# Finer modulation rows, interleaved scores, moved tables and paired heads in a hybrid decoder layer

### Which function is being tuned?

```python
shift, scale, gate = split(silu(c) @ mix_mod_w + mix_mod_b)      # "modulation rows"
h = rmsnorm(x, pre_g) * (1 + scale) + shift
proj = h @ w_in                          # q, k, v, indexer, u (S5), gq, gk, gv, gr, gates
# A: sparse attention: score = sum_h iw[h] * relu(iq[h] . ik); the 128 best keys of each query; softmax; @ v
# B: S5: x_t = A x_(t-1) + B u_t (complex, diagonal); y = Re(C x) + d * u; gelu; GLU
# C: gated linear attention in chunks of 64, rmsnorm, * silu(gr)
merged = sum_i sigmoid(gl_i) * (y_i @ w_branch_i)
x = x + gate * rmsnorm(merged @ w_out, post_g)
shift, scale, gate = split(silu(c) @ ffn_mod_w + ffn_mod_b)
h = rmsnorm(x, ffn_pre_g) * (1 + scale) + shift
u = causal_conv3(h @ w_up); g, v = split(u)
x = x + gate * rmsnorm((gelu(g) * v) @ w_down, ffn_post_g)
```

### What was edited?

- Front: the two halves of each modulation quarter are multiplied apart (`mod_row`), with blocks of u between them; S5's b rows are issued ahead of u's second panel.
- VectorE's first table of inputs (`inputs_table(0)`) comes ahead of the last quarter of h, and the second one behind it.
- The first five index scores are added between the doublings of the phases.
- The output tables `w2` move from `r3` into the region of u, their inputs get places of their own, and `skip` is made earlier. The linear attention's tiles move from `r3` to `r2` and others. So `r3` (places 14 and 15) is filled with the first two gate panels right behind the first value panel.
- Attention: both heads of a pair get their minima, then the fillers, then the scalings of the same pair; the two halves of the GLU product are apart, one ahead of the product with v.
- The last gate row (for the FFN) is spread and copied later.

The diff, cut to its core:

```diff
@@ -98,11 +98,11 @@
-FIRST_PLACES = (9, 4, 6, 3, 0, 5, 7, 8, 1, 2)
-MORE_PLACES = (10, 11, 12, 13, 14, 15)
+FIRST_PLACES = (14, 15, 9, 4, 6, 3, 0, 5, 7, 8, 1, 2)
+MORE_PLACES = (10, 11, 13, 12)
 PLACES = len(FIRST_PLACES) + len(MORE_PLACES)
-BEHIND_TOKENS, BEHIND_MIXERS = range(4, 10), range(10, 14)
-BEHIND_KEYS, BEHIND_FIRST_HALF = 9, (4, 6, 3)
+BEHIND_TOKENS, BEHIND_MIXERS = range(4, 10), (10, 11, 13)
+BEHIND_FRONT, BEHIND_KEYS, BEHIND_FIRST_HALF = (14, 15), 9, (4, 6, 3)
...
         toep = r2.rearrange("p (g j q) -> p g j q", g=SG, j=L)
-        w2 = [r3[:, 2048 * i:2048 * i + 2048].rearrange("p (g j q) -> p g j q", g=GP, j=L) for i in range(2)]
+        w2 = [r_u[:, 2048 * i:2048 * i + 2048].rearrange("p (g j q) -> p g j q", g=GP, j=L) for i in range(2)]
...
         cneg = r_u[:, 2560:2816].rearrange("p (g q) -> p g q", g=GP)
+        cT_again = r_tmp[:, 1536:2048].rearrange("p (c g q) -> p c g q", c=2, g=GP)
+        cneg_again = qtok[:, 0:256].rearrange("p (g q) -> p g q", g=GP)
...
         yback = tiles(r_s5[:, 512:1024], NB)
-        gT = tiles(r_u[:, 3584:4096], NB)
+        gT = tiles(r_ph[:, 1024:1536], NB)
...
         gq = tiles(r_s5[:, 2304:2560], 2)
-        sprev = r3[:, 0:512].rearrange("p (a c e) -> p a c e", a=2, c=2)
+        sprev = r2[:, 1024:1536].rearrange("p (a c e) -> p a c e", a=2, c=2)
         lastp = stat[:, 48:64].rearrange("p (a c) -> p a c", a=2)
-        gatt = tiles(r3[:, 2048:2560], GH)
-        keep, osq, og = r_tmp[:, 1024:1536], r3[:, 3072:3584], r3[:, 3584:4096]
-        e2 = tiles(r3[:, 2560:2816], 2)
+        gatt = tiles(r2[:, 1536:2048], GH)
+        keep, osq, og = r_tmp[:, 1024:1536], r2[:, 0:512], r2[:, 512:1024]
+        e2 = tiles(r_s5[:, 2048:2304], 2)
         gv = tiles(r1[:, 0:2048], NT)
         ktok = tiles(r1[:, 2048:3072], NT)
...
             for m in range(2, 6):
                 mod_load(m)
             sp.wait_ge(gemv_used, 1)
+            sp.dma_start(brow, s5_b).then_inc(b_here, 16)
             load(PAN["u"] + 1)
-            sp.dma_start(brow, s5_b).then_inc(b_here, 16)
             mod_load(6)
             sp.wait_ge(gemv_used, 2)
...
                 wanted, at = LATE[n], LATE_AT[n]
                 if LATE_BEFORE[n] is not None:
                     late_free(sp, LATE[LATE_BEFORE[n]])
+                elif at in BEHIND_FRONT:
+                    sp.wait_ge(gemv_used, MODS - 1)
                 elif at == BEHIND_KEYS:
...
                     dst = dst.rearrange("p (c n) -> p c n", c=2)
                 sp.dma_start(dst, src).then_inc(panel_in[at], 16)
+            EARLY_LATE = len(BEHIND_FRONT) + 1
             for p in EARLY[4:]:
                 if BEFORE[p] is None:
                     sp.wait_ge(state_ready, 2)
                 else:
                     panel_free(sp, BEFORE[p])
                 if p == PAN["q"]:
-                    for n in range(1, 1 + len(BEHIND_FIRST_HALF)):
+                    for n in range(EARLY_LATE, EARLY_LATE + len(BEHIND_FIRST_HALF)):
                         late_load(n)
                 load(p)
+                if p == PAN["v"]:
+                    for n in range(len(BEHIND_FRONT)):
+                        late_load(n)
                 if p == PAN["f5"] + 1:
-                    sp.dma_start(cT, s5_c).then_inc(c_here, 16)
+                    sp.dma_start(cT_again, s5_c).then_inc(c_here, 16)
                     sp.dma_start(gr_places[0], panels[PAN["gr"]]).then_inc(gr_in[0], 16)
                 elif p == PAN["gv"] + 1:
                     panel_free(sp, PAN["gkq"] + 1)
                     sp.dma_start(gr_places[1], panels[PAN["gr"] + 1]).then_inc(gr_in[1], 16)
-                    late_load(0)
-            for n in range(1 + len(BEHIND_FIRST_HALF), len(LATE)):
+                    late_load(EARLY_LATE - 1)
+            for n in range(EARLY_LATE + len(BEHIND_FIRST_HALF), len(LATE)):
                 late_load(n)
             sp.wait_ge(y_out_ready, 1)
...
             side_copied(pool, SIDE["yT"])
-            pool.memset(r3[:, 2048:2560], 0.0).then_inc(g_zero, 1)
             for j in range(L):
                 pool.dma_start(y_dram[:, :, j, :].rearrange("g p m -> p g m"),
                                yblk[SP_ * j:SP_ * j + SP_, :, :]).then_inc(y_store, 16)
             pool.wait_ge(y_store, 16 * L)
             pool.dma_start(yback, y_dram.rearrange("(a g) p j m -> (g p) a (j m)", a=NB)).then_inc(y_in, 16)
+            pool.wait_ge(g_dec, 3)
+            pool.wait_ge(f_tail, 1)
+            pool.memset(r2[:, 1536:2048], 0.0).then_inc(g_zero, 1)
             pool.wait_ge(g_ready, NB)
             pool.dma_start(r_s5[:, 0:1024].rearrange("p (i n) -> p i n", i=2), rows_in).then_inc(rows_here, 16)
...
             gates_copy(0, grow_mix, BW)
             gates_copy(1, grow_h, HW)
-            gates_copy(2, grow_ffn, BW)
             acc_copy(ACC["mT"], m_own.rearrange("p q c t -> p (q c t)"))
             def squares(first, *blocks):
...
             act.wait_ge(x1_ready, 2)
             act.wait_ge(y_sq, 2)
             squares(20, x1, x1_h)
+            gates_copy(2, grow_ffn, BW)
             root(20, 1, 2)
             act.wait_ge(fmod_ready, 1)
...
             t = [r_tmp[:, 256 * i:256 * i + 256].rearrange("p (g q) -> p g q", g=GP) for i in range(4)]
             cmul(bb[:, 0], bb[:, 1], *f, brow[:, 0], brow[:, 1], t)
             st.settle()
-            mod_quarter(3)
-            h_lows(3)
             acc_read(dve, ACC["x"] + NK - 1)
             dve.wait_ge(s5_back, L)
             t = r_tmp.rearrange("p (g i q) -> p g i q", g=GP, i=L)
             powers = [backwards[:, cc].unsqueeze(3).broadcast_to([P, GP, L, SP_]) for cc in range(2)]
             inputs = [bb[:, cc].unsqueeze(2).broadcast_to([P, GP, L, SP_]) for cc in range(2)]
-            for cc, last in ((0, ALU.subtract), (1, ALU.add)):
+            def inputs_table(cc):
                 st.do(tt_(w1T[:, cc], powers[0], inputs[cc], ALU.mult))
                 st.do(tt_(t, powers[1], inputs[1 - cc], ALU.mult))
                 st.settle()
-                st.do(tt_(w1T[:, cc], w1T[:, cc], t, last))
+                st.do(tt_(w1T[:, cc], w1T[:, cc], t, (ALU.subtract, ALU.add)[cc]))
                 st.settle()
+            inputs_table(0)
+            mod_quarter(3)
+            h_lows(3)
+            inputs_table(1)
             dve.sem_inc(s5_tables, 1)
             dve.tensor_copy(h_own, hT[:, :, TILE:T]).then_inc(h_kept, 1)
...
                 st.settle()
                 src = (pc, ps)
             st.do(dve.tensor_copy(rho, mag.unsqueeze(2).broadcast_to([P, GP, NM])))
+            def score_sum(h):
+                if h == 0:
+                    side_copied(dve, SIDE["iw"])
+                side_copied(dve, SIDE["dots"] + h)
+                if h:
+                    dve.wait_ge(score_mul, h)
+                    stt(work[:, :], relu[:, h % 2], iw[:, h:h + 1], work[:, :], ALU.mult, ALU.add).then_inc(score_mul, 1)
+                else:
+                    ts(work[:, :], relu[:, h % 2], iw[:, h:h + 1], None, ALU.mult).then_inc(score_mul, 1)
             for m in (1, 2, 4, 8, 16, 32):
                 t = [r_tmp[:, 512 * i:512 * i + GP * m].rearrange("p (g m) -> p g m", g=GP) for i in range(4)]
...
                     st.do(tt_(pc, S[20], S[21], ALU.subtract))
                     st.do(ts(ps, S[22], 2.0, None, ALU.mult))
                 st.settle()
+                if m < 32:
+                    score_sum((1, 2, 4, 8, 16).index(m))
             st.do(dve.memset(rho[:, :, 0:1], 0.0))
...
                 st.do(tt_(ph[:, cc], ph[:, cc], vblk[:, :].unsqueeze(1).broadcast_to([P, GP, NM]), ALU.mult))
-            side_copied(dve, SIDE["iw"])
-            for h in range(HI):
-                side_copied(dve, SIDE["dots"] + h)
-                if h:
-                    dve.wait_ge(score_mul, h)
-                    stt(work[:, :], relu[:, h % 2], iw[:, h:h + 1], work[:, :], ALU.mult, ALU.add).then_inc(score_mul, 1)
-                else:
-                    ts(work[:, :], relu[:, h % 2], iw[:, h:h + 1], None, ALU.mult).then_inc(score_mul, 1)
+            for h in range(5, HI):
+                score_sum(h)
             dve.wait_ge(score_floor, 1)
             dve.wait_ge(score_mul, HI)
...
                 cmul(xst[:, 0, g, 1:], xst[:, 1, g, 1:], zst[:, 0, g], zst[:, 1, g], ph[:, 0, g], ph[:, 1, g], t)
                 st.settle()
+            for a in range(NB):
+                st.do(ts(skip[:, a].rearrange("p (j m) -> p j m", j=L), uP[:, a, :, NM - NMO:NM], col("s5_d", a), None,
+                         ALU.mult))
             st.do(dve.memset(r_ph[:, 0:1024], 0.0))
...
             st.settle()
             ts(mb, mb, -1.0, BIG, ALU.add, ALU.mult).then_inc(mask_ready, 1)
             dve.wait_ge(c_here, 32)
-            st.do(ts(cneg, cT[:, 1], -1.0, None, ALU.mult))
+            dve.wait_ge(ub_padded, 2)
+            st.do(ts(cneg_again, cT_again[:, 1], -1.0, None, ALU.mult))
             for four in range(2):
```

(82 more changed lines are left out.)

### What does the profiler show before the change?

One profiled execution on the slowest core, in us unless ns is written; L12 is line 12 of the kernel. 1 busy time (PEld: TensorE's weight loads), 2 busy tenths in 40 slices (PEclk: granted clock), 3 DMA queues, 4 the chain that ended last, 5 costly groups with the idle time before them and its releaser, 6 DMA issues.

```text
span 434.1 us, 6689 instructions; the slowest of 8 cores (426.4 to 434.1 us)
## 1 busy us (share of the span) xinstructions
PE 383.8 (88%) x2690; PEld 214.3 (49%) x2690; DVE 212.8 (49%) x500; ACT 165.4 (38%) x309; POOL 52.3 (12%) x69
## 2 busy tenths in 40 slices
PE   0629789999898999999999999979996799999994
PEld 0425556676566676777643444434432334334531
DVE  0732549899349999998016142050322300344641
ACT  3661833540345034041256516562121302434730
POOL 2000034340020022740050000000400000000000
PEclk9968999999698999999999999989999599999998
DMA  7999981599361288761899999973999999999801
GB/s 193 295 276 272 276 311 70 195 222 220 134 238 54 98 257 335 297 243 55 257 292 336 331 328 329 339 309 123 283 338 336 343 320 304 345 344 338 358 1 24
DMA packets 29039, 108.74 MB, mean 250 GB/s; under 512 B 2560, under 2 KB 10896, under 8 KB 22352
## 3 DMA queue, kind: packets, MB, share of 16 engines
q1 hardware_dynamic: 27504, 104.62, 73.8%
q0 software_dynamic: 1360, 3.54, 3.4%
q10 hardware_dynamic: 144, 0.15, 0.1%
HBM read 106.73 MB, written 1.57 MB: 249 GB/s over the span
## 4 chain that ended last, share of the span: by engine, by line
PE 67%; DMA 12%; DVE 9%; ACT 5%; SPq 4%; issue 2%; DVEq 0%; ACTq 0%
PE bank L1564 64%; DMA ring<-panels 9%; DMA wgate_sb<-wgate 3%; SPq L518 2%; PE bank L2135 1%; DVE ring_r L502 1%; PE bank L2060 1%; ACT highs_r L691 1%; ACT r_tmp L967 1%; SPq L511 1%; SPq L534 1%; PE bank L1698 1%; DVE r_ph L1061 0%; DVE r_tmp L1056 0%; ACT r_kv L691 0%
## 5 line engine op out<-in xcount | busy, mean ns | idle before, releaser
L1564 PE MATMUL bank<-h_hi_r,highs_r 128*128 128x512 f32 x80 | 34.8, 435 | 9.9 <-issue 7.2
L1539 DVE SCALAR_TENSOR_TENSOR r_tmp<-r_u,cols_sb,r_tmp 128x64 f32<-128x64 f32 x88 | 20.8, 282 | 28.7 <-ACT r_tmp L1026 27.2
L1564 PE MATMUL bank<-r,r_kv 128*32 128x256 f32 (+3 forms) x320 | 33.0, 414 | 0.6 <-ACT r_kv L691 0.6
L1564 PE MATMUL bank<-h_lo_r,highs_r 128*128 128x512 f32 x80 | 33.0, 413 | 0.0
L1564 PE MATMUL bank<-h_hi_r,ring_r 128*128 128x512 f32 x72 | 30.0, 417 | 0.0
L1564 PE MATMUL bank<-ring_r,h_hi_r 128*128 128x512 f32 (+1 forms) x68 | 26.3, 387 | 0.0
L1564 PEld LDWEIGHTS bank<-h_hi_r,highs_r 128*128 128x128 f32 x80 | 16.3, 203 | 18.7 <-issue 15.7
L691 ACT ACTIVATE r_ph<-bank 128x512 f32<-128x512 f32 (+2 forms) x21 | 10.4, 520 | 37.3 <-PE bank L1564 36.8
L1564 PE MATMUL bank<-ring,r_s 128*32 128x256 f32 (+2 forms) x160 | 24.3, 468 | 0.1
L1564 PEld LDWEIGHTS bank<-r,r_kv 128*32 128x32 f32 (+2 forms) x320 | 14.9, 120 | 18.2 <-issue 14.5
L691 ACT ACTIVATE gemv<-bank 128x512 f32<-128x512 f32 x12 | 7.1, 596 | 41.1 <-PE bank L1564 41.1
(11 more groups left out here) (359 smaller groups left out, 731.4 us busy)
## 6 DMA issues: line engine op xcount, KB each, us to landing
ring<-panels SPq DMA_DIRECT2D x40, 1024.0 KB, 14.6
r<-panels SPq DMA_DIRECT2D x23, 1024.0 KB, 19.1
highs<-panels SPq DMA_DIRECT2D x9, 1024.0 KB, 17.3
h_hi<-panels SPq DMA_DIRECT2D x8, 1024.0 KB, 18.7
h_lo<-panels SPq DMA_DIRECT2D x8, 1024.0 KB, 16.8
ring<-panels SPq DMA_DIRECT2D x8, 512.0 KB, 12.8
r<-panels SPq DMA_DIRECT2D x8, 512.0 KB, 12.2
r<-x SPq DMA_DIRECT2D x4, 512.0 KB, 8.8
```

The source lines that it names most:

```text
L1539: stt(cb[:, j % 2, r, q], uT[:, j % 2, r, q, 2 - back:2 - back + OWN], col("conv_w", (2 - back) * 2 * NF + ch), cb[:, j % 2, r, q], ALU.mu ...
L1564: ins = pe.matmul(dst, w, moving, start=start, stop=stop, **kw)
```

### What were the times without the change?

| what | value |
|---|---|
| timed runs of before | 438.39 and 456.52 us, median 447.45 |
| the profiled execution's own time | 435.87 us |
| its span, slowest core (all cores) | 434.1 us (426.4 to 434.1) |
| PE / weight loads / VectorE / ScalarE / GpSimd busy | 383.8 / 214.3 / 212.8 / 165.4 / 52.3 us |
| moved by DMA | 108.74 MB, mean 250 GB/s |
| chain that ended last | PE 67%, DMA 12%, VectorE 9%, ScalarE 5% |

### What was expected?

TensorE was taken as the bound, busy 383.8 of 434.1 us. Terms 5 + 1 + 2 = 8 us off 435.9 or 438.4 us gave 428 to 430 us; predicted 429.5 us, range 424 to 438 us.

### Faster or slower?

The edit saved 1.4% of the run time.

With the change the kernel took 431.0 us (median of 11 runs, 428.62 to 454.53), without it 442.52 us (10 runs, 434.67 to 460.92). Both medians hold executions in which one die ran at a lower clock; the comparison leaves these out, and gives 0.9863 of the time before (95% interval 0.9822 to 0.9903): 1.4%, or some 6 us, faster. The profiled execution took 430.53 us; its slowest core spans 428.8 us (434.1 before), the median of the cores' spans is 424.5 us (430.3 before).

A forecast was written before the change was run, and what follows sets the result against it.

The forecast's parts named there:

- the key slab: Matmuls of the keys' panels with index scores between: a score behind each doubling returns 2.4 us waiting and clock, 5 us.
- the front: Work ahead of the index transposes: finer modulation rows fill some holes of TensorE but move no byte, 1 us.
- the attention: Wait for scaled probabilities, 3.2 us, plus 1.7 us of clock: paired minima and half of the GLU ahead, 2 us.
- the early gate panels: Early loads into r3: they fill an idle DMA where TensorE hardly ever waits for panels, 0 us.
- should return about half: In the attention: paired minima and half of the GLU ahead return about half of the wait and clock, 2 us.
- The feared case: Attention: norm and gates precede scaling of heads 6 and 7, glu0 waits for gelu; part of the 446 us slow side.
- The feared 3 us: At 60 us: VectorE's table ahead of the last quarter holds TensorE some 3 us; part of the 446 us slow side.
- The moved gate row: Last gate row, for the FFN, spread and copied later: worth 0.

### Why was the prediction right and wrong?

The forecast was 8 us: 5 from the key slab (the scores behind each doubling), 1 from the front (finer modulation rows), 2 from the attention (paired minima, half of the GLU product ahead), and nothing from the early gate panels. Measured were 6 us (ratio 0.9863, 0.9822 to 0.9903), and 431.0 us lies in the range of 424 to 438. The attention gave most of it: 4.4 us, because TensorE no longer stands waiting for scaled probabilities. That the sum comes near is luck: the attention brought more than twice its term, and the key slab and the front brought less than theirs. The numbers of stretches below are medians over the eight cores of one traced execution.

**The main cause: the attention, forecast 2 us, measured 4.4.** In the kernel before, TensorE waited 3.2 us for scaled probabilities in every core, and in the slowest one the clock was 0.63 and then 0.52 for the 4 us behind. The forecast had the right place and the right remedy. The trace says why the wait was there: in the old order the scaling of head 5 stood behind a normalisation that waits for ScalarE's square root, and behind one more minimum. VectorE's timeline before (start us, us, engine, line, operation; L1431 is the scaling, L1438 the minimum, L1414 to L1421 the normalisation):

```profile
283.66 0.49 DVE L1431 TENSOR_SCALAR r_tmp<-r_tmp,asum 128x512 f32<-128x512 f32 x1
...
284.56 0.18 DVE L1414 RECIPROCAL stat<-stat 128x4 f32<-128x4 f32 x1 [0.42 <-ACT stat L919]
284.85 0.69 DVE L1418 TENSOR_TENSOR r<-r,stat 128x512 f32<-128x512 f32 x1
...
285.64 0.69 DVE L1421 TENSOR_TENSOR r<-r,r_u 128x512 f32<-128x512 f32 x1
286.25 0.68 DVE L1438 CUSTOM_DVE_ANT_0 r_tmp<-bank,mb 128x512 f32<-128x512 f32 x1
...
287.06 0.48 DVE L1431 TENSOR_SCALAR r_tmp<-r_tmp,asum 128x512 f32<-128x512 f32 x1
```

After the change both scalings of the pair are done before the next minimum, and TensorE, busy with half of the GLU product, comes later still:

```profile
279.74 0.49 DVE L1451 TENSOR_SCALAR r_tmp<-r_tmp,asum 128x512 f32<-128x512 f32 x1
...
280.33 0.49 DVE L1451 TENSOR_SCALAR r_tmp<-r_tmp,asum 128x512 f32<-128x512 f32 x1
...
281.64 0.69 DVE L1459 CUSTOM_DVE_ANT_0 r_tmp<-bank,mb 128x512 f32<-128x512 f32 x1 [0.82 <-PE bank L1584]
```

What failed is the step "should return about half": a discount that no row carried. The two readings it stood on, 3.2 us of wait and 1.7 us of clock, add to 4.9, and 4.4 came back. With this part put back, the kernel rose from 0.9863 to 0.9958 of the time before, and the attention went back from 44.3 to 48.5 us. With only VectorE's order put back it stayed at 44.3 us, and with only the GLU half put back it was 43.5 us: each of the two edits is enough, and both together bring 0.8 us less than the pairs alone. The parts show in the cores: before, the attention took 46.95 us in the two cores whose clock stayed at 1.00 behind the wait, and 48.4 to 48.7 in the other six, so the wait was worth some 3.4 us over the 43.5 and the clock 1.7. The feared case, in which the normalisation ahead of the last scalings and the GLU's wait for the gelu hold TensorE, did not come: its waits in the attention are 0.5 and 0.3 us, and neither is for these.

**The key slab, forecast 5 us, measured 2.7.** The forecast said that a score behind each doubling frees the relu buffers in step, and so gives back the 2.4 us of waiting and the clock behind it. That was right: with the scores put back behind the whole doubling, the 2.4 us wait was there again in all eight cores, and the slab took 45.6 us. The step that failed is that the early gate panels "fill an idle DMA, where PE hardly ever waits for panels: 0". It was true only beside the wait: with the scores put back and the gate panels still early, no core waited for a panel, since the panels landed while TensorE waited for the scores. Without that wait, TensorE waited 1.0 to 3.7 us in every core for a panel that stands in the queue behind the 2 MB of gate panels. With these two loads issued later, behind the panels named f3, no core waited for a panel, and the slab took 41.3 us in every one, against 43.8 in the changed kernel and 46.5 before. So without the early loads the slab came out 5.2 us shorter than before, the forecast's 5, and in the changed kernel's trace the loads took 2.5 of them back. That size is not firm: in four more traces with the loads early the slab took 41.6 to 43.8 us, so they cost 0.3 to 2.5 us. How much of the 5.2 us is of the scores alone was not separated; putting them back cost 1.8 to 4.0 us, by the trace that it is compared with. The DMA engines, at a share of 0.03 from 112 to 118 us in the kernel before, were less free than they looked: with the wait gone and the gate loads later they were at 0.48 there.

**The front, forecast 1 us won, measured none.** The median core starts its index transposes at 78.7 us, against 78.5 before (76.9 to 79.9 in five more traces with the same front). The step was that the finer order of rows "fills some holes of PE, but moves no byte: 1 us". The rows fill more than that: in the slowest core TensorE's longest hole, 7.2 us ahead of 30.8 us, is down to 3.7. First before, then after (start us, us, engine, line, operation, idle before):

```profile
30.81 0.77 PE L1564 MATMUL bank<-h_hi_r,highs_r 128*128 128x512 f32 x1 [7.24 <-issue]
```

```profile
27.42 1.93 PE L1584 MATMUL bank<-ring,cpad 128*32 128x512 f32 x8 [3.71 <-DMA ring<-panels]
```

What the step left out is where TensorE runs into the next load. It now comes sooner to the product of index keys and gate rank, and there it waits for wgate (the gate weights, on whose semaphore this product waits): 16 KB that are issued behind 1 MB panels and took 16.4 us from issue to landing. First the windows before, then after, of core 5 (length, busy of PE, PEld, DVE, ACT, POOL, clock, DMA share, GB/s):

```profile
58.00:61.00 3.00, 3.00 (x20) 2.33 (x17) 0.08 (x1) 0.60 (x1) 0.84 (x1) 1.00 0.67 178
61.00:64.00 3.00, 1.41 (x7) 0.84 (x6) 1.20 (x3) 2.47 (x4) 2.42 (x6) 1.00 0.95 329
64.00:67.00 3.00, 3.00 (x8) 1.28 (x8) 2.52 (x3) 2.26 (x2) 2.06 (x2) 1.00 0.85 353
67.00:70.00 3.00, 3.00 (x10) 1.65 (x9) 3.00 (x2) 0.00 (x0) 2.85 (x2) 1.00 0.04 16
```

```profile
58.00:61.00 3.00, 0.77 (x7) 0.68 (x7) 2.41 (x3) 0.37 (x1) 1.02 (x2) 1.00 0.95 276
61.00:64.00 3.00, 0.68 (x1) 0.48 (x2) 1.20 (x2) 3.00 (x5) 2.59 (x5) 0.66 0.98 340
64.00:67.00 3.00, 3.00 (x5) 1.08 (x4) 3.00 (x3) 1.36 (x1) 2.55 (x2) 0.50 0.45 188
67.00:70.00 3.00, 3.00 (x7) 1.20 (x6) 2.96 (x2) 0.00 (x0) 2.85 (x2) 0.71 0.06 25
```

With wgate issued right behind the small weights, TensorE did not wait for it at all, every core had a clock of 1.00 over this work, and the median core came to the index transposes at 74.9 us, against 78.7 in the changed kernel and 78.5 before. So the finer rows with wgate in time were worth 3.6 us where the forecast had 1, and with wgate late nothing of it was left. In core 5 the 16 KB of wgate took 13.9 to 16.4 us from issue to landing in the seven traces in which they stand behind those panels, and 11.2 us when issued ahead of iq's and k's. The Trainium skill, in DMA: Bandwidth & Descriptors, section Queues, rings and completion order, has each DMA engine consume the descriptors of a queue in order; these times fit that.

**What was rightly put at nothing.** The feared 3 us, in which VectorE's first table ahead of the last quarter of h holds TensorE, did not come: in the slowest core the waits for the low part of h are 1.4 us in sum, 2.6 before. The moved gate row shows no difference above 0.2 us in the last stretch. The stretch from 124 to 253 us, with the values, the linear attention and the S5 output, is the same to 0.1 us.

Open is what the finer rows are worth apart from the other edits of the front, what the tables' move in the memory is worth beyond making room, and why the early loads hold TensorE in some traces more than in others; none was tried. That an earlier wgate and later gate panels help is shown in their stretches, and not beyond the interval in the whole time.

### What carries over to other kernels?

When a wait is removed, ask what the engine will run into next: here a 1 MB panel took back up to 2.5 of the 5.2 us that the key slab could win, and a 16 KB load all of the 3.6 us of the front. A small load that gates a stage is worth trying ahead of the large ones in the queue (here it brought the index transposes from 78.7 to 74.9 us), and an idle DMA in a profile can be the shadow of the very wait that the change takes away. Two edits that fill the same hole are worth one: add their gains only after each has been looked at alone. And read a stretch in more than one trace before its size is believed: the same key slab took 41.6 us in one and 43.8 in another.

### What was not expected of the hardware?

- The same wait of TensorE does not always cost the same clock. Behind the 3.2 us wait of the attention the clock fell in six of eight cores of the kernel before, and in two it stayed at 1.00, 1.7 us cheaper. Nor does the loss grow with the wait: in the changed kernel the core that waited 2.2 us for wgate took 19.9 us for the work behind it, the one that waited 4.6 us took 19.7, and one that waited 1.5 us took 17.0.
- In one group of four kernels TensorE was granted less in the last stretch: with wgate issued earlier 0.91 in the mean from 340 to 400 us in core 5, while it was busy all 60 us, against 0.98 in the changed kernel's trace and 1.00 in two later ones. The last stretch then took 130.2 to 135.5 us in cores 4 to 7 and 126.8 to 129.9 in cores 0 to 3, against 126.0 to 127.8. In windows of 2 us it shows as a level of its own, neither full nor half: the two cores of the kernel with wgate issued earlier whose attention took 46.3 us had it there too, without any idle time. Core 7, with 1.00 until 272 us:

```profile
276.00:278.00 2.00, 2.00 (x6) 0.79 (x5) 1.69 (x7) 0.71 (x2) 0.00 (x0) 0.81 1.01 319
```

What sets this is open.
